# First loads in order of use, first value weights split in the projection, and a new order of the attention's start

**Profiler page.** The page is one execution under the profiler, slowest core; times in us unless marked ns, Lnnn a source line. Parts: engine busy times, 40 slices in busy tenths (PEclk is TensorE's granted clock), DMA queues, the critical chain, the costliest instruction groups (busy, mean ns, idle before and its releaser), DMA issues. The chain is left out here.

```text
span 621.7 us, 13854 instructions; the slowest of 8 cores (615.5 to 621.7 us)
## 1 busy us (share of the span) xinstructions
PE 575.5 (93%) x4209; PEld 542.0 (87%) x4209; DVE 466.4 (75%) x852; ACT 390.2 (63%) x888; POOL 160.5 (26%) x153
## 2 busy tenths in 40 slices
PE   6999988799999999999999999879699799999992
PEld 4889988699999899999999999757488799999991
DVE  2866677568988998789978999834868685666765
ACT  3577655458868887688877888645445554444434
POOL 5225170444112123212122212412325300000042
PEclk9999998999999999999999999989999899999996
DMA  7666744301000100000000001058395066666501
GB/s 197 195 192 188 235 133 144 83 23 51 2 14 23 31 23 16 0 24 31 23 14 23 14 2 69 2 186 199 136 284 171 24 183 191 177 187 183 167 2 67
DMA packets 23239, 60.77 MB, mean 98 GB/s; under 512 B 3116, under 2 KB 11100, under 8 KB 22236
## 3 DMA queue, kind: packets, MB, share of 16 engines
q1 hardware_dynamic: 22736, 59.29, 31.8%
q10 hardware_dynamic: 432, 0.59, 0.4%
HBM read 55.51 MB, written 4.37 MB: 96 GB/s over the span
## 5 line engine op out<-in xcount | busy, mean ns | idle before, releaser
L804 ACT ACTIVATE room<-b_ring,neg_max 128x384 f32<-128x384 f32 (+2 forms) x128 | 74.5, 584 | 11.4 <-DVE neg_max L965 10.2
L58 PE MATMUL m_banks<-m_h_hi,m_w_hi 128*128 128x260 f32 x256 | 73.0, 285 | 3.2 <-DVE m_h_lo L1578 2.7
L60 PE MATMUL m_banks<-m_h_hi,m_w_lo 128*128 128x260 f32 x256 | 73.0, 285 | 0.0
L59 PE MATMUL m_banks<-m_h_lo,m_w_hi 128*128 128x260 f32 x256 | 72.9, 285 | 0.0
L962 DVE TENSOR_REDUCE b_cmax<-b_ring 128x1 f32<-128x384 f32 (+2 forms) x128 | 68.8, 553 | 2.2 <-PE b_ring L60 1.3
L910 PE MATMUL b_pool<-identity,room 128*128 128x128 f32 (+1 forms) x416 | 63.2, 273 | 2.4 <-DVE b_pt_lo L987 1.6
L423 DVE TENSOR_TENSOR p_tile_lo<-room,p_tile_hi 128x1024 fp32r<-128x1024 f32 (+2 forms) x30 | 38.0, 1272 | 27.3 <-ACT p_tile_hi L284 26.4
L747 POOL TENSOR_TENSOR spare<-spare,b_q_sines 32x260 f32<-32x260 f32 x16 | 11.8, 735 | 181.0 <-DVE spare L975 181.0
L910 PEld LDWEIGHTS b_pool<-identity,room 128*128 128x128 f32 (+1 forms) x416 | 48.2, 136 | 10.0 <-issue 5.4
L987 DVE TENSOR_TENSOR b_pt_lo<-b_pool,b_pt_hi 128x384 fp32r<-128x384 f32 x96 | 51.5, 552 | 5.1 <-ACT b_pt_hi L815 4.4
L815 ACT ACTIVATE b_pt_hi<-b_pool 128x384 fp32r<-128x384 f32 x96 | 45.3, 491 | 13.0 <-PE b_pool L910 12.4
(11 more groups left out here) (314 smaller groups left out, 1885.3 us busy)
## 6 DMA issues: line engine op xcount, KB each, us to landing
room<-w_mix SPq DMA_DIRECT2D x30, 512.0 KB, 4.3
m_raw<-w_mix SPq DMA_DIRECT2D x18, 512.0 KB, 4.2
room<-x_keys SPq DMA_DIRECT2D x14, 512.0 KB, 4.4
room<-w_own SPq DMA_DIRECT2D x11, 512.0 KB, 4.0
spare<-w_uq SPq DMA_DIRECT2D x16, 192.0 KB, 2.4
latents<-p_kv SPq DMA_DIRECT2D x3, 512.0 KB, 6.2
room<-unit_weights SPq DMA_DIRECT2D x2, 768.0 KB, 9.4
spare<-w_kv SPq DMA_DIRECT2D x4, 288.0 KB, 6.4
```

The lines of the kernel that those rows point to most:

```text
L58: nc.tensor.matmul(out, w_hi, x_hi, start=start, stop=False)
L59: nc.tensor.matmul(out, w_hi, x_lo, start=False, stop=False)
L60: return nc.tensor.matmul(out, w_lo, x_hi, start=False, stop=stop)
L804: nc.scalar.activation(p[:, at:at + w], ring[:, n % RING, 0:w], ACT.Exp, bias=own.nmax[:, u, h:h + 1], accum_out=own.csum[:, u, h, x:x + 1 ...
```

**Starting point.**

| what | us |
|---|---|
| median of 3 runs | 624.74 (623.79 to 671.71) |
| the profiled execution, its time | 623.25 |
| its span (slowest core) | 621.7 |
| span of the eight cores | 615.5 to 621.7 |
| TensorE busy | 575.5 (93%) |
| VectorE busy | 466.4 (75%) |
| ScalarE busy | 390.2 (63%) |
| GpSimd busy | 160.5 (26%) |
| GpSimd's rounding of the key marks, at 121.67 and 126.20 us | 3.63 each |
| VectorE's subtraction of a tile, at 82.50 us (beside GpSimd) and at 101.99 us | 2.06 and 1.23 |
| first projection matmul; first matmul of the attention | 8.27; 115.51 |

**Computes.**

```python
# D_MODEL 1024, SEQ 2048, 16 meta tokens, 16 heads, KV_LORA 256, QK_ROPE 32, float32
proj = h @ w_in
c_q, c_kv, k_rope, z = jnp.split(proj, [384, 640, 672], axis=-1)
q = rms_norm(c_q, q_norm_g) @ w_uq                 # 16 heads of 64 + 32
q_rope, k_rope = rope(q[..., 64:], cos, sin), rope(k_rope, cos, sin)
c_kv = rms_norm(c_kv, kv_norm_g)
k_nope, v = c_kv @ w_uk, c_kv @ w_uv
s = (q_nope k_nope + q_rope k_rope) * scale         # masked by chunks of 64 frames
o = softmax(s) @ v
h = layer_norm(ALPHA * h + (o * silu(z)) @ w_o)     # then a gated short convolution
```

**Change tried.** All first loads go out on one queue (SyncE's), the meta tile first, then the key weights in four parts, then the frame tiles; of six small constants three move behind, and the own columns' x comes in four parts between the tiles. The key marks are loaded and rounded in the projection, the first value weights are loaded and split there too, and the gates use four banks instead of two. In the projection's strings the roots and gates are moved. The attention's strings are new throughout: they begin with a key part, then the first query, four more key parts and three scores ahead of the first value part; all three strings of the attention contain the same counts of letters as before.

```diff
-PROJECT_TENSOR = "KKKKKKKKKKKTKTKKTKTKKTWTWWWMTWTWTWTWTWTWTW"
-PROJECT_SCALAR = "HHHQHQHQHQHQHQHQXAHRQXHQHRQHTQXHTQXHQHTRQHTQHQHTQHTHRHHCTZHTZHTZHTZGHTZHTZZTZ"
-PROJECT_VECTOR = "LLLALALALALALAVLLILVLILTLTLVLTILTLLTVLQTILQLQMLTCLTNLTLTGLTLTT"
+PROJECT_TENSOR = "KKKKKKKKKKKTKTKKTKTKKTWTWWWTMWTWTWTWTWTWTW"
+PROJECT_SCALAR = "HHHQHQHQHQHQHQHQXAHRQXHQHRQHTQXHTQXHQHTRQHTQHQHTQHTHRHHTHTCZHTZZHTZGHTZHTZTZZ"
+PROJECT_VECTOR = "LLLALALALALALAVLLILVLILTLTLVLTILTLLTVLQTLQILQLTMLTCLTNLTGLTLTT"
...
-        own_bank = lambda w: 1 + w if w < KQ else 4 + (w - KQ) % 2
+        own_bank = lambda w: 1 + w if w < KQ else (4, 5, 1, 2)[(w - KQ) % 4]
...
+            sp.dma_start(raw[:, 0, 0:width(0)], tile_source(0)).then_inc(tile_in[0], 16)
             for n, of in enumerate(WKV):
                 sp.dma_start(wkv_raw[:, of], ins["w_kv"][:, of]).then_inc(wkv_in[n], 16)
-            for j in range(tile_parts(2)):
-                cols = part_cols(2, j)
-                sp.dma_start(raw[:, 2, cols], tile_source(2)[:, cols]).then_inc(landed(2, j)[0], 16)
-            sp.dma_start(pos_own, ins["pos_own"].to_broadcast([P, OC])).then_inc(const_in, 16)
...
+            for i in HALVED:
+                if i == 2:
+                    sp.dma_start(pos_own, ins["pos_own"].to_broadcast([P, OC])).then_inc(const_in, 16)
...
+                for j in range(tile_parts(i)):
+                    cols = part_cols(i, j)
+                    sp.dma_start(raw[:, i, cols], tile_source(i)[:, cols]).then_inc(landed(i, j)[0], 16)
...
+                if i == 4:
+                    sp.dma_start(k_marks, ins["k_marks"]).then_inc(own.marks_in, 16)
+                if 5 <= i < 9:
+                    sp.dma_start(xo_raw[:, XO_PARTS[i - 5]], ins["x_own"][:, XO_PARTS[i - 5]]).then_inc(xo_in, 16)
...
+                if i == 24:
+                    sp.wait_ge(roped, 4)
+                    sp.dma_start(wv_raw, ins["w_uv"][0]).then_inc(own.first_in, 16)
...
+            pool.wait_ge(own.marks_in, 16)
+            for e in range(2):
+                pool.wait_ge(set_, 12 + e)
+                round_hi(nc, own.k_hi[MARKED, e], k_marks, own.zero[MARKED, 0:1]).then_inc(set_, 1)
...
-            act.dma_start(raw[:, 0, 0:width(0)], tile_source(0)).then_inc(tile_in[0], 16)
-            for j in range(tile_parts(1)):
-                cols = part_cols(1, j)
-                act.dma_start(raw[:, 1, cols], tile_source(1)[:, cols]).then_inc(landed(1, j)[0], 16)
...
 TENSOR_ORDER = (
-    "qkkvvvvvkkvSSSkvvSSSqTTSvTSSTSqTSVTTSVTVTTSSTkSkkSTVSVTSkkTSVVqSSTSTVTTSTVVvvvTSvvSSTvvqSVTTTSVSTSkkSTVSkSvTSVkSTVvSSkST"
+    "kqkkkkSSSvvvvTSSvvqSTTSvSTvSSSvSqTSTSTTVTVTkSVTkSTkVSVTkSSTkVVqTSVTSSTTSTVVvvvTSSvSTSvvvSqTSSTTVVTTVkSkSkkVSTVSvSTvSTkSS"
...
```

More of the change, by code:

```diff
@@ L83 @@
 WKV_PARTS, HALVED = 4, (1, 2)
+EARLY_Z = KD - 3
 GROUPED = [(0, 5), (5, 9), (9, 13), (13, KB)]
 LATENTS_OUT = [14, 17, 20, 25]
-PROJECT_TENSOR = "KKKKKKKKKKKTKTKKTKTKKTWTWWWMTWTWTWTWTWTWTW"
-PROJECT_SCALAR = "HHHQHQHQHQHQHQHQXAHRQXHQHRQHTQXHTQXHQHTRQHTQHQHTQHTHRHHCTZHTZHTZHTZGHTZHTZZTZ"
-PROJECT_VECTOR = "LLLALALALALALAVLLILVLILTLTLVLTILTLLTVLQTILQLQMLTCLTNLTLTGLTLTT"
+PROJECT_TENSOR = "KKKKKKKKKKKTKTKKTKTKKTWTWWWTMWTWTWTWTWTWTW"
+PROJECT_SCALAR = "HHHQHQHQHQHQHQHQXAHRQXHQHRQHTQXHTQXHQHTRQHTQHQHTQHTHRHHTHTCZHTZZHTZGHTZHTZTZZ"
+PROJECT_VECTOR = "LLLALALALALALAVLLILVLILTLTLVLTILTLLTVLQTLQILQLTMLTCLTNLTGLTLTT"
 def stage_project(nc, own, ins):
@@ L105, in stage_project @@
         xo_hi, xo_lo = sb("p_xo_hi", [P, KD, OC], F32R), sb("p_xo_lo", [P, KD, OC], F32R)
-        kv, rope = sb("p_kv", [P, KB, KVR]), sb("p_rope", [P, KB, P])
-        pos, ang = sb("p_pos", [P, KQ * OC], I32), sb("p_ang", [P, ANGLES])
+        kv, rope = sb("p_kv", [P, KB, KVR]), sb("p_rope", [P, KB, 6 * 16])
+        pos, ang = sb("p_pos", [P, OC + KB], I32), sb("p_ang", [P, ANGLES])
         pos_own, pos_keys = pos[:, 0:OC], pos[:, OC:OC + KB]
@@ L112, in stage_project @@
         before = rope.rearrange("p b c -> p (b c)")
-        junk, turns, quarter = before[:, 0:KVL], before[:, KVL:KVL + ANGLES], before[:, KVL + ANGLES:KVL + 2 * ANGLES]
+        turns, quarter = before[:, 0:ANGLES], before[:, ANGLES:2 * ANGLES]
+        k_marks = kv.rearrange("p b c -> p (b c)")[MARKED, 8 * KVR:8 * KVR + T]
         free = own.spare[:, (KQ + KKV) * P:]
@@ L117, in stage_project @@
         qms, qrt, qtmp = (free[:, (KQ + n) * OC:(KQ + n + 1) * OC] for n in range(3))
-        EARLY_Z = KD - 2
-        z_of = lambda m: xo_raw[:, m] if m < EARLY_Z else (qms, qrt)[m - EARLY_Z]
-        sq = pos[:, :].bitcast(F32).rearrange("p (k t) -> p k t", t=OC)
+        z_of = lambda m: xo_raw[:, m] if m < EARLY_Z else (qms, qrt, qtmp)[m - EARLY_Z]
+        sq, wv_raw = xo_raw[:, EARLY_Z:], ang[:, 0:WEIGHT_WIDTH["v"]]
         ss, ms, rt, tmp, key_at = (stats[:, n, :] for n in range(5))
         banks = ctx.enter_context(nc.psum_tensor("p_banks", [P, 8, 512], F32))
+        junk = banks[:, 5, 0:KVL]
         tile_in = [sem(f"tile_in{i}") for i in range(RAW1)]
@@ L173, in _ @@
         def _(sp):
+            sp.dma_start(raw[:, 0, 0:width(0)], tile_source(0)).then_inc(tile_in[0], 16)
             for n, of in enumerate(WKV):
                 sp.dma_start(wkv_raw[:, of], ins["w_kv"][:, of]).then_inc(wkv_in[n], 16)
-            for j in range(tile_parts(2)):
-                cols = part_cols(2, j)
-                sp.dma_start(raw[:, 2, cols], tile_source(2)[:, cols]).then_inc(landed(2, j)[0], 16)
-            sp.dma_start(pos_own, ins["pos_own"].to_broadcast([P, OC])).then_inc(const_in, 16)
[L180 to L184, removed]
+            for i in HALVED:
+                if i == 2:
+                    sp.dma_start(pos_own, ins["pos_own"].to_broadcast([P, OC])).then_inc(const_in, 16)
+                    sp.dma_start(pos_keys, ins["pos_keys"]).then_inc(const_in, 16)
+                    sp.dma_start(spun[:, :], ins["spun"]).then_inc(const_in, 16)
+                for j in range(tile_parts(i)):
+                    cols = part_cols(i, j)
+                    sp.dma_start(raw[:, i, cols], tile_source(i)[:, cols]).then_inc(landed(i, j)[0], 16)
             for i in range(RAW1, tiles):
@@ L187, in _ @@
                 sp.dma_start(raw[:, i % RAW1, 0:width(i)], tile_source(i)).then_inc(tile_in[i % RAW1], 16)
+                if i == 4:
+                    sp.dma_start(k_marks, ins["k_marks"]).then_inc(own.marks_in, 16)
+                if 5 <= i < 9:
+                    sp.dma_start(xo_raw[:, XO_PARTS[i - 5]], ins["x_own"][:, XO_PARTS[i - 5]]).then_inc(xo_in, 16)
                 if i == 6:
-                    sp.dma_start(xo_raw[:, :, :], ins["x_own"]).then_inc(xo_in, 16)
+                    sp.dma_start(own.gkv[:, :], ins["gain_kv"]).then_inc(xo_in, 16)
+                    sp.dma_start(gq[:, :], ins["gain_q"]).then_inc(xo_in, 16)
+                    sp.dma_start(ident[:, :], ins["ident"]).then_inc(xo_in, 16)
                 if i == 12:
@@ L216, in _ @@
             pool.wait_ge(set_, 7)
[L217 to L220, removed]
+            nc.gpsimd.memset(own.k_lo[MARKED].bitcast(F32), 0.0).then_inc(set_, 1)
+            pool.wait_ge(set_, 8)
+            pool.wait_ge(const_in, 48)
             for n, to in enumerate((turns, quarter)):
@@ L225, in _ @@
                                         spun[:, 2 + n * ROPE:2 + (n + 1) * ROPE].rearrange("p (b c) -> p b c", b=1).to_broadcast([P, KB, ROPE]), ALU.add).then_inc(set_, 1)
+            pool.wait_ge(own.marks_in, 16)
+            for e in range(2):
+                pool.wait_ge(set_, 12 + e)
+                round_hi(nc, own.k_hi[MARKED, e], k_marks, own.zero[MARKED, 0:1]).then_inc(set_, 1)
+            pool.wait_ge(set_, 14)
             def rest_of_x(n):
@@ L257, in _ @@
             for n, (a, b) in enumerate(((x1, cos), (x2, sin), (x1, sin), (x2, cos))):
-                nc.gpsimd.tensor_tensor(part(4 + n), a, b, ALU.mult).then_inc(roped, 1)
+                nc.gpsimd.tensor_tensor(part(2 + n), a, b, ALU.mult).then_inc(roped, 1)
             pool.wait_ge(roped, 4)
[L260 to L265, removed]
+            nc.gpsimd.tensor_tensor(part(0), part(2), part(3), ALU.subtract).then_inc(roped, 1)
+            nc.gpsimd.tensor_tensor(part(1), part(4), part(5), ALU.add).then_inc(roped, 1)
+            pool.wait_ge(own.first_in, 48)
+            for n, (k, of) in enumerate((("q", own.w_raw["q"]), ("k", own.w_raw["k"]), ("v", wv_raw))):
+                round_hi(nc, own.w_hi[k][:, :], of, own.zero[:, 0:1]).then_inc(own.w_hi_done, 1)
                 pool.wait_ge(own.w_hi_done, n + 1)
-                nc.gpsimd.tensor_tensor(own.w_lo[k][:, :], own.w_raw[k], own.w_hi[k][:, :].bitcast(F32), ALU.subtract).then_inc(own.w_split, 1)
-            pool.wait_ge(own.w_split, 2)
+                nc.gpsimd.tensor_tensor(own.w_lo[k][:, :], of, own.w_hi[k][:, :].bitcast(F32), ALU.subtract).then_inc(own.w_split, 1)
+            pool.wait_ge(own.w_split, 3)
         @block.scalar
         def _(act):
```

(87 more changed lines are left out.)

**Predicted.** TensorE was taken to bound the kernel, with its idle time in the first 132 us to be won. 2.5 + 2 + 0.5 + 2.5 - 1 = 6.5 us, from 624.7 to about 618 us, likely 613.5 to 622.

**Effect.** The kernel now needs 0.66% more time.

The changed kernel takes 628.45 us (median, 627.53 to 638.41) against 624.06 us before; the ratio is 1.0066, with a 95% interval of 1.0049 to 1.0084. It is slower by about 4 us, where 618 us was forecast.

A forecast was written before the change was run, and what follows sets the result against it.

The forecast's parts named there:

- 1 us charged for GpSimd's work beside VectorE: Projection, 20 to 30 us: TensorE's 3.5 us of waits for tile splits stay and may grow; 1 us charged as loss.
- 2 us at the query norm's root: Query norm: moved root removes most of a 1.8 us wait, a transpose fills part of a 1.1 us wait; 2 us gained.
- 0.5 us of clock: Granted clock was 0.91 from 80 to 100 us, after waits around the query norm; 0.5 us counted as gain.
- 2.5 us at the start: Start: loads in order of use shorten TensorE's 4.0 us wait for the key weights' split; 2.5 us gained.
- 2.5 us at the handover: Handover to attention: 2.6 us value-weights wait goes, table load leaves the query's chain, a bank wait may come; net 2.5 us.
- the feared wait for a bank: Handover: new order needs a pool bank freed by a key part's split behind the query's chain; counted within net 2.5 us.
- The strongest way to the other side: Attention: busy VectorE stalls TensorE's in-order queue; three per cent more idle over 270 us leaves 626 us; no separate chance.

**Why the prediction was wrong.**

The prediction forecast 6.5 us of gain, and the kernel became slower by 4.4 us (628.45 against 624.06 us, ratio 1.0066, 1.0049 to 1.0084). The main cause: the change moved GpSimd's rounding of the key marks, two instructions that took 3.63 us each and that read and write SBUF, into the stretch in which VectorE works through the rotary angles and the tiles' splits. There VectorE and GpSimd took turns. Two of VectorE's instructions that take 0.99 and 0.58 us took 4.42 and 3.82 us, the next tile's split came late, TensorE stood 6.2 us and then ran 4.7 us at the lower of its two clock levels, 1.2 GHz (these lengths are those of the slowest core). With ScalarE doing the same rounding at nearly the same place, and loads and the attention's strings unchanged, the kernel took 621.62 us, and the attention started 7.1 us sooner. With nothing but the early rounding by GpSimd put into the kernel before, the attention started 7.8 us later and even the fastest execution took 631.47 us.

Point by point:

- **The step that failed: 1 us charged for GpSimd's work beside VectorE.** The prediction saw the place: VectorE busy 9.06 of 10 us between 20 and 30 us, and GpSimd's rounding moved there. The size was taken from a subtraction that needed 2.06 us instead of 1.23 us beside GpSimd, as if both merely ran slower. But GpSimd's instructions beside it lasted only 1.0 to 1.5 us each (two took 3.05 us together, four 4.12 us). In the changed kernel VectorE's instructions lasted until the one of GpSimd was over, so the cost goes by the length of GpSimd's instruction, here 3.63 us, once for each of the two. Reckoned so, the rows at hand gave up to 7.3 us. Measured: 628.45 - 621.62 = 6.8 us, or 6.1 us by the ratios to before (1.0066 and 0.9968). TensorE's stretch at the lower clock level behind the wait, some 2 us of this on the slowest core, was in no term of the sum.
- **The Trainium skill, SBUF — State Buffer, section "Who interferes with whom",** states that VectorE and GpSimd share a port pair, that this is an exclusive lock, and that a VectorE instruction with two SBUF inputs contends with a GpSimd instruction that reads SBUF, not with one that only writes. The runs agree: beside GpSimd's reading roundings a subtraction of a tile took 4.40 us instead of 1.23 us; with GpSimd writing zeros to the same rows it took 1.23 us and the kernel 621.23 us.
- **2 us at the query norm's root, and 0.5 us of clock.** For the root's wait this was wrong in sign: TensorE's wait behind the root's chain grew from 1.8 to 3.3 us. The 1.1 us wait for the squares, of which a part was to be filled, went altogether on all eight cores. No clock was won: on the slowest core the granted clock was 0.89 from 94 to 110 us, where before it was 0.90 from 85 to 102 us. The change had put a second collision of the same kind at the root, the split of the first value weights, which the prediction counted only as a gain at the handover. With that split put behind the norm, on top of the marks on ScalarE, the time went from 621.62 to 619.51 us: it cost 2.1 us. Even so TensorE's wait behind the root was 2.1 us (median of eight cores), not less than before; what the root's new place brings by itself was not run.
- **2.5 us at the start.** The direction was right, the size was not: TensorE's wait for the key weights fell from 3.5 to 2.15 us (median of eight cores), 1.35 us.
- **2.5 us at the handover.** The 2.6 us wait for the value weights went and the feared wait for a bank came (1.5 us, where it was 0.4 us). The attention, to the start of the halo stage, is shorter by 1.4 us in the changed kernel. With both collisions out of the way, the new strings of the attention gave 619.51 us and the old ones 622.16 us, so 1.9 (by the ratios) to 2.65 us of the gain hang on the new strings.
- **The strongest way to the other side, stalls over the whole attention, did not happen.** The attention became shorter. The kernel ended on that side through the term that the sum had charged with 1 us.
- Without its two collisions (marks on ScalarE, value weights split behind the norm) the change brings 4.4 us (619.51 against 623.87 us in the same series, ratio 0.9943, 0.9924 to 0.9963), where the gains had been summed to 7.5 us. So about 60% of the forecast gain was there, and a cost of 8.9 us (7.7 us by the ratios) stood against it instead of 1 us.

**What to carry to other kernels.**

When work of GpSimd is moved, look at what VectorE does in that stretch. If both read SBUF, charge one VectorE instruction with the rest of the GpSimd instruction that runs, for each GpSimd instruction, and not with a slowdown in per cent; that it works on 32 partitions only, as here, does not help: what counts is that it lasts 3.6 us. Idle time of GpSimd is no room where VectorE feeds TensorE out of SBUF: give such work to ScalarE, or to a stretch in which VectorE reads PSUM.

When a wait is taken away, ask what the same engine would wait for next: here, with the attention's old strings, the early split of the value weights left a wait for a bank of 3.0 us where there had been 2.6 us for the split and 0.4 us for a bank.

**What the runs showed of the hardware.**

- VectorE's busy time in the profile holds the time in which it waits for its turn: 9.72 us of 10 us in five instructions, of which 6.67 us were beyond the lengths that two of them had in the kernel before. No line of VectorE's or TensorE's waits there names GpSimd; the sign is an instruction far above the length that it has elsewhere (4.42 us against 0.99 us).
- GpSimd and VectorE take turns by instruction. The two roundings back to back, 8.65 us together, let one instruction of VectorE (0.99 us) through between them on the changed kernel's slowest core. On one core of the run with nothing but the early marks, two short ones got through (0.43 us for 128 x 260 was not held, 0.73 us for 128 x 544 took 3.96 us).
- The kernel before rounded the same marks at the attention's start, at 121.67 and 126.20 us, at 3.63 us each, while VectorE subtracted from PSUM. Of its four subtractions of 128 x 512 from 125.5 to 130.5 us, two ran beside the second rounding, and all four took 0.69 us. With one operand in PSUM nothing was held up, and the roundings kept their length as well.
- ScalarE rounds the same 32 x 2064 values in 1.93 us, where GpSimd needs 3.63 us, and delays nobody on VectorE.
